# Two attention stages of a two-layer trunk: head outputs made turned, a query norm moved into the maxima's pass

**Profiler page.** The page is one execution under the profiler, slowest core; times in us unless marked ns, Lnnn a source line. Parts: engine busy times, 40 slices in busy tenths (PEclk is TensorE's granted clock), DMA queues, the critical chain, the costliest instruction groups (busy, mean ns, idle before and its releaser), DMA issues.

```text
span 1462.8 us, 17984 instructions
## 1 busy us (share of the span) xinstructions
PE 1420.9 (97%) x6692; PEld 1173.0 (80%) x6692; DVE 1164.8 (80%) x1035; ACT 955.5 (65%) x827; POOL 8.4 (1%) x49
## 2 busy tenths in 40 slices
PE   7899999999988999999999999999999999999998
PEld 6778788887867888888888888888888888888886
DVE  6974554546786899899888899889888988888987
ACT  5473544335574777777777777767777776777774
POOL 2000000000000000000000000000000000000000
PEclk9999999999999999999999999999999999999999
DMA  8403755365513799999999999989999999999993
GB/s 277 157 30 137 257 182 189 114 223 173 185 47 101 253 386 367 355 378 375 331 358 371 375 346 375 379 306 368 373 368 359 368 366 322 374 376 354 369 375 129
DMA packets 181600, 421.53 MB, mean 288 GB/s; under 512 B 9240, under 2 KB 12364, under 8 KB 181516
## 3 DMA queue, kind: packets, MB, share of 16 engines
q1 hardware_dynamic: 178460, 418.56, 79.9%
q0 software_dynamic: 560, 1.59, 0.4%
q10 hardware_dynamic: 2496, 0.23, 0.1%
HBM read 419.28 MB, written 1.06 MB: 287 GB/s over the span
## 4 chain that ended last, share of the span: by engine, by line
PE 85%; DVE 8%; ACT 3%; issue 2%; DMA 1%; ACTq 0%; DVEq 0%
PE ps L1681 26%; PE ps L1683 26%; PE ps L1682 25%; DVE w_lo L1028 2%; PE ps L2054 2%; DVE w_lo L1439 1%; PE ps L1781 1%; DVE h L1568 1%; PE ps L2020 1%; PE ps L1775 1%; ACT w_hi L641 1%; PE ps L1774 1%; PE ps L1796 1%; ACT w_hi L879 1%; PE ps L2032 0%
## 5 line engine op out<-in xcount | busy, mean ns | idle before, releaser
L1439 DVE TENSOR_TENSOR w_lo<-raw,w_hi 128x2048 fp32r<-128x2048 f32 x336 | 768.6, 2291 | 105.8 <-ACT w_hi L879 105.0
L879 ACT ACTIVATE w_hi<-raw 128x2048 fp32r<-128x2048 f32 x336 | 644.7, 1919 | 243.0 <-PE ps L1683 242.9
L1681 PE MATMUL ps<-w_hi,xT_hi 128*128 128x512 f32 (+2 forms) x1312 | 514.8, 392 | 13.4 <-issue 4.8
L1683 PE MATMUL ps<-w_hi,xT_lo 128*128 128x512 f32 (+2 forms) x1312 | 507.7, 387 | 0.0
L1682 PE MATMUL ps<-w_lo,xT_hi 128*128 128x512 f32 (+2 forms) x1312 | 506.9, 386 | 0.0
L1681 PEld LDWEIGHTS ps<-w_hi,xT_hi 128*128 128x128 f32 x1312 | 246.9, 188 | 66.2 <-issue 10.0
L1683 PEld LDWEIGHTS ps<-w_hi,xT_lo 128*128 128x128 f32 x1312 | 246.8, 188 | 50.8
L1682 PEld LDWEIGHTS ps<-w_lo,xT_hi 128*128 128x128 f32 x1312 | 247.1, 188 | 47.2
L1681 PE MATMUL ps<-w_hi,hT_hi 128*128 128x512 f32 (+1 forms) x548 | 215.4, 393 | 2.4 <-DVE hT_lo L1042 2.4
L1028 DVE TENSOR_TENSOR w_lo<-raw,w_hi 128x2048 fp32r<-128x2048 f32 (+4 forms) x65 | 138.3, 2138 | 97.8 <-ACT w_hi L641 97.7
L1683 PE MATMUL ps<-w_hi,hT_lo 128*128 128x512 f32 (+1 forms) x548 | 213.6, 390 | 0.0
(11 more groups left out here) (264 smaller groups left out, 691.2 us busy)
## 6 DMA issues: line engine op xcount, KB each, us to landing
raw<-in_od_ex_gate_dram SPq DMA_DIRECT2D x112, 1024.0 KB, 6.0
raw<-in_od_ex_up_dram SPq DMA_DIRECT2D x112, 1024.0 KB, 6.2
raw<-in_od_ex_down_dram SPq DMA_DIRECT2D x112, 1024.0 KB, 6.1
raw<-in_od_w_qkv_dram SPq DMA_DIRECT2D x12, 1024.0 KB, 5.1
raw<-in_ev_ff_gate_dram SPq DMA_DIRECT2D x10, 1024.0 KB, 5.3
raw<-in_ev_ff_up_dram SPq DMA_DIRECT2D x10, 1024.0 KB, 6.0
raw<-in_ev_ff_down_dram SPq DMA_DIRECT2D x10, 1024.0 KB, 4.9
raw<-in_ev_w_in_dram SPq DMA_DIRECT2D x5, 1024.0 KB, 9.0
```

The costliest lines, as they stand in the source:

```text
L879: act.activation(w_hi[:, (DENSE + q) % SPLIT, :], raw[:, r, :], ACT.Copy).then_inc(hi_ready, 1)
L1439: dve.tensor_tensor(w_lo[:, k, :], raw[:, raw_of(DENSE + q), :], w_hi[:, k, :].bitcast(F32), ALU.subtract).then_inc(lo_ready, 1)
L1681: pe.matmul(out, x_hi, hi, start=start, stop=False)
L1683: return pe.matmul(out, x_lo, hi, start=False, stop=stop)
```

**Old kernel.**

- median of 3 runs: 1467.06 us (1467.06 to 1467.47)
- profiled execution, its own time: 1464.9 us
- span of the profiled execution: 1462.8 us
- TensorE products, VectorE, ScalarE busy: 97%, 80%, 65% of the span
- mean granted TensorE clock: 0.994 of 2.4 GHz
- chain that ended last: TensorE 85%, VectorE 8%, ScalarE 3%, issue 2%, DMA 1%

**Computes.**

```python
# layer 0: (A) latent attention, 8 heads, and (B) band attention, 8 heads, head outputs of 64
s = (q_nope @ k_nope.T + q_rot @ k_rot.T) * scale        # A; q, k RMS-normalised per head
s = qc @ k_band.T * dh ** -0.5 + bias                    # B; bias from a table of distances
p = softmax(where(mask, s, -inf)); out = p @ v
h = h + concat(ya, yb) @ ev_w_out                        # then a dense SwiGLU
# layer 1: (C) differential attention, 8 heads of two maps, head outputs of 128
q = partial_rope(rmsnorm(q, g_qn)); k = partial_rope(rmsnorm(k, g_kn))
a = softmax(s1) - lam * softmax(s2)
o = a @ v;  y = rmsnorm(o, g_sub) * (1 - lam_init)
h = h + y @ od_w_out                                     # then a top-2-of-8 expert SwiGLU
```

**Change tried.** In layer 0 the weights of a head are normalised on VectorE right after the exponentials, and the values are multiplied as the stationary side, so that the outputs come turned, two heads of 64 rows to a PSUM tile, and are split straight from PSUM. Score products of two band heads are issued alternately. The loop goes by pairs, with two dummy products to a pair; the turning of the band heads lies inside it, and the first output chunks run in its last two rounds. ScalarE makes all copies of turned weights; the scaled bias is made by ScalarE and GpSimd instead of VectorE. In layer 1 the queries are turned ahead of the last chunk of the input projection; their norm is no pass of its own but the factor of the scores' pass; gains are folded into the rotation's tables; the keys' turned copies are shared by VectorE and ScalarE; the output norm takes squares and outputs from PSUM, and the softmax's first sum cancels in it; a weight split leaves the head loop.

```diff
 # TensorE, layer 0
-            for i in range(heads + VALUE_LAG):
-                ...
-                if TURN_LAG <= i < heads + TURN_LAG:
-                    n = i - TURN_LAG
-                    turn_p(n, exp_done, n + 1, s0, n % S0)
-                keep_busy(2)
-                ...
-            out_projection(0)
+            for i in range(PAIRS_0 + 2):
+                if i < A_HEADS // 2:
+                    for head in (2 * i, 2 * i + 1):
+                        scores(head, ...)
+                elif i < PAIRS_0:
+                    ...
+                    band_scores(2 * i)
+                if i == 2:
+                    turn_band(1)
+                for head in (2 * i - 3, 2 * i - 2):
+                    if 0 <= head < A_HEADS + B_HEADS:
+                        turn_p(head, p_normed, head + 1, s0, head % S0)
+                if i == 1:
+                    pe.wait_ge(qk_normed, 2)
+                    turn_band(0)
+                ...
+                if i == PAIRS_0:
+                    values_turned(i - 2, value)
+                    heads_chunk(0)
+                elif i > PAIRS_0:
+                    heads_chunk(1)
+                    values_turned(i - 2, value)
+                elif i >= 2:
+                    keep_busy(2, hT_hi)
+                    values_turned(i - 2, value)
+            for k in range(2, DC - 2):
+                heads_chunk(k)
+    # values_turned, for a pair of heads: t the key tile, m the head
+            for t in range(TT):
+                for m in range(2):
+                    p = pt0[:, (2 * c + m) % 4, :]
+                    rows = slice(m * A_V, (m + 1) * A_V)
+                    if t == 0:
+                        pe.matmul(ps[rows, TURNED_BANK[u], a:a + T], v(2 * c + m, 0), p[:, 0:T], start=True, stop=False)
+                    else:
+                        pe.matmul(ps[rows, TURNED_BANK[u], a + P:a + T], v(2 * c + m, 1), p[:, T:384], start=False, stop=True).then_inc(pv_done, 1)
 # VectorE, layer 0
+            def normalize(head):
+                dve.wait_ge(exp_done, head + 1)
+                link(dve.reciprocal(rinv[:, head, :], psum_l[:, head, :]))
+                for t, (a, n) in enumerate(((0, P), (P, T))):
+                    p = s0[:, head % S0, a:a + n]
+                    ins = dve.tensor_scalar(p, p, rinv[:, head, t:t + 1], None, ALU.mult)
+                ins.then_inc(p_normed, 1)
 # TensorE, layer 1
-            project(1, "qkv", 3 * C_MIX, 2, range(QKV_J))
-            ... turn queries and keys ...
+            project(1, "qkv", 3 * C_MIX, 2, range(QKV_J - 1))
+            ... turn queries ...
+            project(1, "qkv", 3 * C_MIX, 2, [QKV_J - 1])
+            ... turn keys ...
 # VectorE, layer 1: queries
-                for t in range(TT):
-                    r = part_groups(rs, m)[:, t, :]
-                    ins = dve.tensor_tensor(part[:, t], part[:, t], r.unsqueeze(2).to_broadcast([P, C_GROUPS, C_DH]), ALU.mult)
+                if m == 0:
+                    link(dve.tensor_scalar(q_factor[:, :, :], part_groups(rs, 0), -C_DH ** -0.5, None, ALU.mult))
+                else:
+                    ... as before ...
 # VectorE, layer 1: loop and output norm
-                if i == C_HEADS // 2:
-                    split_to(AT["out1", 0, 0] + 2)
                 if i >= DIFF_LAG:
                     difference(i - DIFF_LAG)
-                if i in (7, 9):
-                    head_outputs(1, (i - 7) // 2)
-            output_norm(0)
-            for g in (2, 3):
-                head_outputs(1, g)
-            low_y(1, 0)
-            split_to(AT["out1", 0, 0] + 3)
-            output_norm(1)
-            low_y(1, 1)
+                if i == C_HEADS:
+                    output_sums(0)
+            for g in range(2):
+                outputs_normed(g)
+            low_y(0)
+            output_sums(1)
+            split_to(AT["out1", 0, 0] + 2)
+            for g in (2, 3):
+                outputs_normed(g)
+            split_to(AT["out1", 0, 0] + 3)
+            low_y(1)
```

More of the change, by code:

```diff
@@ L413, in trunk @@
         stored = sem("stored")
[L417 to L419 removed]
+        SCORE_BANKS = ((0, 1, 6) * 4 + (1, 6, 1, 6), (0, 1, 6) * 5 + (0,))
+        TURNED_BANK = (4, 5, 4, 0)
+        PAIRS_0 = (A_HEADS + B_HEADS) // 2
+        OUTPUT_TURN_BANK = (6, 7, 2, 3)
+        VALUE_LAG = 4
+        DIFF_LAG, TURN_LAG = 2, 3
         def part_groups(x, m):
@@ L433, in score_bank, with score_before, output_bank, turned_outputs @@
         def score_bank(unit):
[L434 to L439, removed]
+            return SCORE_BANKS[unit // 16][unit % 16]
+        def score_before(unit):
+            found = [v for v in range(unit // 16 * 16, unit) if score_bank(v) == score_bank(unit)]
+            return found[-1] if found else None
+        def output_bank(n):
+            return (4, 5, 0, 1)[n // 2], [t * 4 * C_DH + n % 2 * 2 * C_DH for t in range(TT)]
+        def turned_outputs(u):
+            return ps[:, TURNED_BANK[u], :].rearrange("p (a b) -> p a b", b=T)
         GATHER_BANK = (2, 0, 2, 0)
@@ L673, in norm_roots, with project @@
                                scale=1.0 / D, bias=eps[:, 0:1]).then_inc(root_ready, 1)
-            def project(kind, layer, u, total, chunks):
+            def project(kind, layer, u, total, chunks, ahead=SPLIT + 1):
                 for j in chunks:
@@ L679, in project @@
                     n = AT[kind, j, 1]
-                    split_to(n + SPLIT + 1 if kind != "in" else min(n + SPLIT + 1, AT["out0", 0, 0]))
+                    split_to(n + ahead if kind != "in" else min(n + SPLIT + 1, AT["out0", 0, 0]))
                     if j == 0:
@@ L699, in exponentials, with turn_p, heads_hi, turn_y @@
                                bias=negmax[:, u, 1:2], accum_out=psum_l[:, u, 1:2]).then_inc(exp_done, 1)
-            def turn_p(head, pt):
+            def turn_p(head, pt, slots):
                 act.wait_ge(p_psum, head + 1)
[L704 to L708, removed]
+                if head >= slots:
+                    act.wait_ge(pv_done, head - slots + 1)
+                act.activation(pt[:, head % slots, :], ps[:, 2 + head % 2, 0:384], ACT.Copy).then_inc(p_turned, 1)
+            def heads_hi(u):
+                act.wait_ge(pv_done, 4 * u + 4)
+                act.activation(xT_hi[:, 2 * u:2 * u + 2, :], turned_outputs(u), ACT.Copy).then_inc(yT_hi, 1)
+            def turn_y(half):
                 for t in range(TT):
                     f = 2 * half + t
-                    act.wait_ge(yT_psum, 4 * layer + f + 1)
-                    scale = 1.0 if layer == 0 else gcol[:, G_SUB:G_SUB + 1]
-                    act.activation(xT_hi[:, 4 * half:4 * half + 4, t * P:(t + 1) * P], blocks(f), ACT.Copy,
+                    act.wait_ge(yT_psum, f + 1)
+                    scale = gcol[:, G_SUB:G_SUB + 1]
+                    act.activation(xT_hi[:, 4 * half:4 * half + 4, t * P:(t + 1) * P], blocks(OUTPUT_TURN_BANK[f]), ACT.Copy,
                                    scale=scale).then_inc(yT_hi, 1)
@@ L781, in _ @@
                     exponentials(i, i, s0, i % S0)
[L782 to L785, removed]
+                if i in (2, 3):
+                    t = i - 2
+                    turn_q(8 + 2 * t, qtb[:, :, t * P:(t + 1) * P], P, G_BQ, 4)
+                if i >= TURN_LAG:
+                    turn_p(i - TURN_LAG, pt0, 4)
+                if i in (8, 12, 16):
+                    heads_hi(i // 4 - 2)
+            heads_hi(3)
             split_to(WIDE_FROM + SPLIT - 1)
@@ L1114, in copy_out, with rotate, turn_k, scores @@
                                   ALU.mult).then_inc(proj_vec[layer], 1)
[L1116 to L1121, removed]
+            def rotate(x1, x2, cos1, sin2, cos2, sin1, tmp):
+                dve.tensor_tensor(tmp[0], x1, cos1, ALU.mult)
+                dve.tensor_tensor(tmp[1], x2, sin2, ALU.mult)
+                dve.tensor_tensor(tmp[2], x2, cos2, ALU.mult)
+                link(dve.tensor_tensor(tmp[3], x1, sin1, ALU.mult))
                 dve.tensor_tensor(x1, tmp[0], tmp[1], ALU.subtract)
                 link(dve.tensor_tensor(x2, tmp[2], tmp[3], ALU.add))
-            def turn_k(f, dst, rows, col):
+            def turn_k(f, dst, rows, col, bank=None):
                 dve.wait_ge(qk_psum, f + 1)
-                dve.tensor_scalar(dst, blocks(f % 4)[0:rows], gcol[0:rows, col:col + 1], None, ALU.mult).then_inc(k_turned, 1)
-            def scores(u, unit, s, slot, factor, added, slot_head):
+                dve.tensor_scalar(dst, blocks(f % 4 if bank is None else bank)[0:rows], gcol[0:rows, col:col + 1], None, ALU.mult).then_inc(k_turned, 1)
+            def scores(u, unit, s, slot, factors, added, slot_head):
                 dve.wait_ge(scores_psum, unit + 1)
@@ L1136, in scores, with heads_lo, low_y @@
                 for t, (a, n) in enumerate(((0, P), (P, T))):
```

(199 more changed lines are left out.)

166 lines of the change are left out of this document (90 added, 76 removed).

**Effect.** Faster: a run takes 0.57% less time than it did.

The changed kernel takes 1459.43 us (median of 4, 1457.31 to 1460.64) against 1467.26 us: ratio 0.9943, 95% interval 0.9931 to 0.9954, 7.8 us faster. The forecast was 1447 us, 1438 to 1458; the time lies above it.

What follows compares the result with a forecast made beforehand. TensorE was taken to set the end, on 85% of the chain of waits, and to bound layer 0's loop. Layer 0 about 13 us and layer 1 about 7 us: 1467 - 13 - 7 = 1447 us, range 1438 to 1458.

Steps and rivals of the forecast that it cites:

- Layer 1, forecast 7 us: Layer 1's stage: wait and weight split gone, about 4.5 us together, and a shorter chain, some 2.5 us; about 7 us.
- a 1.5 us wait: Layer 1, ahead of the turning: queries lose their norm pass, so TensorE's 1.5 us wait goes.
- a 2.2 us split that left it: Layer 1's head loop: the 2.20 us weight split leaves it; with the norm wait gone, about 4.5 us together.
- a 4.5 us wait: Layer 1's head loop: TensorE waits 4.5 us for the difference there, which the departing weight split should ease.
- the chain from the last difference to the output projection: Layer 1's end: squares and norm taken from PSUM shorten the chain to the output projection by some 2.5 us.
- Layer 0 starts earlier, forecast 4 us: Before layer 0's head loop: the loop starts without the band heads, about 4 us earlier.
- Layer 0's drain, forecast 4 us: After layer 0's loop: two of eight output chunks, 2.8 us each, fill the 9.00 us drain; 4 us.
- Layer 0's loop, forecast 4.7 us shorter: Layer 0's head loop, TensorE the bound: 3.7 us from fewer dummies plus 1 us from overlap in array halves.
- 3.7 us for dummies that go: Layer 0's loop: dummies once a pair instead of once a head save 8 x 0.46 = 3.7 us.
- what the pairs save: Layer 0's loop: turned values and paired band scores may overlap in halves of the array, counted as 1 us.
- close behind: Layer 0's loop: VectorE and ScalarE, 13.03 and 13.50 of 19.00 us busy before, come near TensorE with added work.
- The strongest way to slower: Layer 0's loop and output projection: TensorE's waits lower its clock, 22 us doubles, 1469 us or more; slower 0.07.

**Why the prediction was wrong.**

The kernel became 7.8 us faster, and layer 1 is the cause: with layer 1's part alone and layer 0 as before the kernel took 1460.87 us against 1467.56 us, 6.7 us less. Layer 0, from which most was expected, gave 2 us.

- **Layer 1, forecast 7 us: 6.5 us, right in sum.** Queries without a norm pass of their own and keys copied by two engines bring the first scores 2.55 us earlier within the stage (forecast: a 1.5 us wait); the loop from there to the last difference is 1.69 us shorter (forecast: about 3 us, for a 2.2 us split that left it and part of a 4.5 us wait, which fell to 2.7 us); the chain from the last difference to the output projection is 2.22 us shorter (forecast 2.5 us). The sum is closer than its pieces, as the first gave 1 us more and the second 1.3 us less than forecast; there was luck in that. This division is read from the traces; its pieces were not run singly.
- **Layer 0 starts earlier, forecast 4 us: 3.2 us.** The step held, but its price was put at nothing: normalising the band heads' queries and keys (2.36 us on VectorE) and turning them (1.06 and 1.11 us on TensorE) now lie in the loop, and TensorE's first wait there, 3.3 us, stands behind that normalising.
- **Layer 0's drain, forecast 4 us: 5.1 us**, from last scores to first output product 10.55 us before and 5.42 us after. About half a microsecond of it was not kept: from the first output product to the end it takes 22.13 instead of 21.58 us, with the turning of the last head's weights and the last pair's values now among the output products.
- **Layer 0's loop, forecast 4.7 us shorter: 5.7 us longer. This is the step that failed.** From first to last scores it took 30.48 us before and takes 36.19 us. The forecast let TensorE stay the bound: 3.7 us for dummies that go, and "1 us more" for what the pairs save, with VectorE and ScalarE "close behind" by their busy time. The 3.7 us counted too few: as the first two rounds have no dummies at all, ten of sixteen pairs of them went, 4.6 us at 0.46 us. TensorE's other work fell too: the scores of two band heads, start to start, went from 1.70 to 0.86 us and the values of two heads from 1.42 to 0.81 us. TensorE was then idle for 11.8 of the 41.61 us from first scores to first output product, while VectorE was busy 32.57 and ScalarE 29.64 us: no engine was the bound, the order of the hand-overs was.

The Trainium skill, in "TensorE: Matmul & The Clock Gate", Part 3, says that products on different row or column groups of the array run concurrently; the trace agrees, with 0.86 us for two band heads' scores where one after the other took 1.70 us.

Besides the work of the band heads two things hold the loop, and runs show both. First a ring: TensorE turns a head only when VectorE has normalised it behind the maxima of the scores just issued, and multiplies values only when ScalarE has copied the weights behind the exponentials of the same scores. With the normalising put ahead of the maxima alone, TensorE's waits moved from the normalising (10.3 us, then 2.8) to ScalarE's copies (1.2 us, then 9.2), and the way from first scores to first output product became only 1.3 us shorter. With turning one head later and values one pair later, at the same work, layer 0 ended at 135.54 instead of 139.73 us and the kernel took 1453.97 us. Second the weight splits that stand inside the loop on ScalarE and VectorE: with them cut to 64 columns on top of that, layer 0 ended at 128.51 us, 7.0 us earlier still, of which the clock may be some 1.5 us (TensorE busy 27.90 instead of 29.44 us for the same products; an estimate). The kernel before had the same splits in its loop, where TensorE's 2.40 us a head covered them. That this last end lies 13.3 us before the 141.78 us of the kernel before, the size of the forecast, proves nothing: the forecast did not count on leaving splits out, and they must be made somewhere.

Two rivals do not explain it. With as many dummy products to a pair as before, the lower-clock stretch at 103 to 107 us went, and the time was the same (1459.73 us); the stretch at 82 to 88 us stayed, worth some 1.7 us by the same instructions at the full clock in another of the kernels. With VectorE's normalising left out, 11.3 us of work, layer 0 ended only 1.6 us earlier, and with later turning as well it ended at 137.07 us, no earlier than with later turning alone.

The strongest way to slower, the lower clock through loop and output projection, came only in small part: the granted clock was 0.92 in the loop and 1.00 in the output projection.

**What to carry to other kernels.**

When a change takes work from the engine that bounds a loop, the loop's next limit can be a ring of hand-overs rather than the next fullest engine: write down, for one round, what each engine must have from the others before it can issue, and give every such value a round of lead. Work that stands in the loop for a later stage, as weight splits, is free only while another engine covers it; price it again once that engine is relieved. Here 72%, 78% and 71% busy on the three engines at once was the sign of it.

**What the runs showed of the hardware that was not expected.**

Products in halves of the array overlapped almost fully even in float32: the scores of two band heads (eight products as the trace counts them) took 0.86 us, start to start, instead of 1.70 us. The granted clock fell to 0.50 for a few microseconds after TensorE had been idle for 3.3 us (78.85 to 82.15 us; the clock was 0.50 at 84 to 86 us) and was back at 1.00 from 88 us, within the loop. The idle stretch alone does not tell when it falls: with the normalising put ahead of the maxima, TensorE was idle for 2.75 us at the same place and the clock stayed at 1.00 from 82 to 88 us; it was 0.58 from 91 to 95 us, after 1.98 us of idle. The store that closes the kernel ended 5.8 us after VectorE's last instruction in the profiled execution of the changed kernel and 3.9 us after it in that of the kernel before.
